# Block 0 of a three-block fp32 transformer kernel: where side loads, pool weights, bias banks and gate rows go

## The edit

The pool weights leave the ring and get a place of their own, loaded by GpSimd's queue. That queue loads rows of the bias, the router's weights, `p_2`, the constants and the pool weights in this order, behind the landing of the first unit of `w_in` (`raw_loaded[0]`); before, `p_2` and the router's weights were its first large loads. The bias product uses the two wide banks and stands between q and k. Gate rows are a product of ones with `mod_part`, with `ada_b` added on VectorE from a broadcast load; `mod_turn(2)`, `mod_turn(5)` and their columns are gone. VectorE splits the coming units before it waits for the squares of q and k, and the router's split stands behind those squares.

```diff
@@ weight_stream
-    u += [("poolw",)]
-DIRECT = ("poolw", "ba", "bp", "pproj")
+DIRECT = ("ba", "bp", "pproj")
@@ tensor
             def gate_rows(g):
-                moved(pe, "mod", 2 + 3 * g)
+                pe.wait_ge(gemv_step, 16 * (3 + 3 * g))
                 for n in range(2):
                     o = bank_open(pe, ("grow", g, n))
-                    for c in range(4):
-                        s = modc[:, (2 + 3 * g) * KD + 4 * n + c:(2 + 3 * g) * KD + 4 * n + c + 1]
-                        last = mm(o[:, c * P:(c + 1) * P], s.broadcast_to([P, P]), ident, start=True, stop=True)
-                    bank_full(last, ("grow", g, n))
+                    bank_full(mm(o[:, :], ones[:, :], mod_part[2 + 3 * g][:, n * 512:(n + 1) * 512], start=True, stop=True),
+                              ("grow", g, n))
...
             project(("in", 0), ("q", 0), ("norm", 0))
+            pe.wait_ge(loaded["relrev"], 16)
+            for n, b in ((0, X), (1, Y)):
+                o = bank_open(pe, ("bias", n), b)
+                for i in range(2):
+                    last = mm(o[:, 512 * i:512 * i + 512], anti, relrev[:, 4 * n + 2 * i:4 * n + 2 * i + 2, :], start=True, stop=True)
+                bank_full(last, ("bias", n))
             project(("in", 1), ("k", 0))
-            pe.wait_ge(loaded["relrev"], 16)
-            for n in range(4):
-                o = bank_open(pe, ("bias", n))
-                bank_full(mm(o[:, :], anti, relrev[:, 2 * n:2 * n + 2, :], start=True, stop=True), ("bias", n))
             qk_turn(0, 0)
...
-                    pw = direct(("poolw",), 4, P)
+                    pe.wait_ge(loaded["poolw"], 16)
...
-                    free_direct()
                 project(("in", 4 + j), ("gate", j))
-                if j in (0, 2):
-                    mod_turn(2 + j // 2)
+                if j == 2:
+                    mod_turn(3)
...
-                if j == 5:
-                    mod_turn(5)
@@ gpsimd
-            for l in range(2):
-                pool.dma_start(psrc[:, l], ...).then_inc(loaded["p"], 16)
-            pool.dma_start(router[:, :, :], ...).then_inc(loaded["router"], 16)
             moved(pool, "relv")
             pool.dma_start(rel_dram, relv[0:HEADS]).then_inc(rel_stored, 16)
             pool.wait_ge(rel_stored, 16)
...
+            pool.wait_ge(raw_loaded[0], 16 * 3)
             pool.dma_start(relrev, rows).then_inc(loaded["relrev"], 16)
+            pool.dma_start(router[:, :, :], ...).then_inc(loaded["router"], 16)
+            for l in range(2):
+                pool.dma_start(psrc[:, l], ...).then_inc(loaded["p"], 16)
             pool.dma_start(consts[:, C_GE:], a["shape_consts"][:, C_GE:]).then_inc(loaded["consts"], 16)
+            pool.dma_start(pool_w, a["pool_w"][0].rearrange("g c d -> c g d")).then_inc(loaded["poolw"], 16)
+            moved(pool, "score", 0, PAIRS - 1)
+            pool.dma_start(gate_row, bias_row(2)).then_inc(gate_bias, 16)
+            pool.wait_ge(*h_ready.after(1, TT - 1))
+            pool.dma_start(gate_row, bias_row(5)).then_inc(gate_bias, 16)
@@ scalar
             split_to(3)
+            qk_stats(0)
             act.wait_ge(loaded["router"], 16)
             fn(rh, router[:, :, :], ACT.Copy).then_inc(router_hi, 1)
-            qk_stats(0)
@@ vector
-            def qk_rows(l):
-                for w in range(2):
+            def qk_rows(l, ws=range(2)):
+                for w in ws:
                     for tt in range(TT):
+                        keep_ahead(dve, ("qk"[w], l, tt))
...
             split_to(3)
-            dve.wait_ge(router_hi, 1)
-            V.tensor_tensor(rl, router[:, :, :], rh.bitcast(F32), ALU.subtract).then_inc(router_lo, 1)
-            qk_rows(0)
-            for n in range(4):
+            qk_rows(0, (0,))
+            for n in range(2):
                 o = result(dve, ("bias", n))
...
+            qk_rows(0, (1,))
             qk_gains(0)
+            dve.wait_ge(router_hi, 1)
+            V.tensor_tensor(rl, router[:, :, :], rh.bitcast(F32), ALU.subtract).then_inc(router_lo, 1)
...
+            def gate_row_out(g):
+                dve.wait_ge(gate_bias, 16 * (g + 1))
+                for n in range(2):
+                    o = result(dve, ("grow", g, n))
+                    row = gate_row[:, n * 512:(n + 1) * 512]
+                    read_out(V.tensor_tensor(row, row, o[:, :], ALU.add), ("grow", g, n))
+            gate_row_out(0)
```

More of the change, by code:

```diff
@@ L245, in fused_blocks @@
         gate_a = wk(15872, TT, D)
-        mod_part = [wk({1: 16896, 3: 11776}.get(pc, 17920), D) for pc in range(6)]
+        mod_part = [wk({1: 16896, 3: 11776, 4: 5120}.get(pc, 17920), D) for pc in range(6)]
         pp = wk(ARENA - TT * D, TT, D)
+        pool_w = wk(ARENA - GROUPS * P - P, GROUPS, P)
         vrow = wk(0, NVT, P)
@@ L355, in signal @@
             return Signal(sem(name), events)
-        loaded = {k: sem(f"loaded_{k}") for k in ("ident", "consts", "x", "vrow", "rel", "relrev", "p", "router")}
+        loaded = {k: sem(f"loaded_{k}") for k in ("ident", "consts", "x", "vrow", "rel", "relrev", "p", "poolw", "router")}
         rel_stored = sem("rel_stored")
@@ L365, in fused_blocks @@
         cact_ready, gemv_step = sem("cact_ready"), sem("gemv_step")
+        gate_bias = sem("gate_bias")
         acol_ready = signal("acol_ready", [(0,), (1,)])
@@ L479, in source @@
                 return kn(a["w_in"][0], u[2], u[1])
-            if k == "poolw":
-                return a["pool_w"][0].rearrange("g c d -> c g d")
             if k in ("ba", "bp"):
@@ L797, in _ @@
                             o = bank_open(pe, ("poolF", g // 2))
-                        last = mm(o[:, (g % 2) * S:(g % 2 + 1) * S], pw[:, g, :], poolT[:, g, :], start=True, stop=True)
+                        last = mm(o[:, (g % 2) * S:(g % 2 + 1) * S], pool_w[:, g, :], poolT[:, g, :], start=True, stop=True)
                         if g % 2:
                             bank_full(last, ("poolF", g // 2))
-                    free_direct()
                 project(("in", 4 + j), ("gate", j))
-                if j in (0, 2):
-                    mod_turn(2 + j // 2)
+                if j == 2:
+                    mod_turn(3)
                 prob_turn(j)
@@ L1235, in _, with bias_row @@
         def _(pool):
+            def bias_row(pc):
+                row = a["vector_rows"][VROWS["ada_b"][0] + pc * KD:VROWS["ada_b"][0] + (pc + 1) * KD, :]
+                return bass.AP(tensor=row.tensor, offset=row.offset, ap=[[0, P], [1, D]])
             pool.dma_start(relw[0:BUCKETS, :], a["rel_bias"]).then_inc(loaded["rel"], 16)
             pool.dma_start(relsel[0:BUCKETS + 1, :], a["shape_buckets"]).then_inc(loaded["rel"], 16)
-            for l in range(2):
-                pool.dma_start(psrc[:, l], a["p_2"][l, 0].rearrange("(t p) d -> p t d", p=P)).then_inc(loaded["p"], 16)
-            pool.dma_start(router[:, :, :], a["router_w_2"][0].rearrange("(k p) e -> p k e", p=P)).then_inc(loaded["router"], 16)
             moved(pool, "relv")
@@ L1245, in _ @@
             rows = bass.AP(tensor=rel_dram.tensor, offset=rel_dram.offset, ap=[[1, P], [RELV, HEADS], [1, S]])
+            pool.wait_ge(raw_loaded[0], 16 * 3)
             pool.dma_start(relrev, rows).then_inc(loaded["relrev"], 16)
+            pool.dma_start(router[:, :, :], a["router_w_2"][0].rearrange("(k p) e -> p k e", p=P)).then_inc(loaded["router"], 16)
+            for l in range(2):
+                pool.dma_start(psrc[:, l], a["p_2"][l, 0].rearrange("(t p) d -> p t d", p=P)).then_inc(loaded["p"], 16)
             pool.dma_start(consts[:, C_GE:], a["shape_consts"][:, C_GE:]).then_inc(loaded["consts"], 16)
+            pool.dma_start(pool_w, a["pool_w"][0].rearrange("g c d -> c g d")).then_inc(loaded["poolw"], 16)
[3 more added lines that the diff above has]
+            pool.dma_start(gate_row, bias_row(5)).then_inc(gate_bias, 16)
             pool_steps = [0]
@@ L1461, in _ @@
                 fn(gate[:, :, :], gate[:, :, :], ACT.Sigmoid).then_inc(*sig_ready.mark(n))
-            for n in range(2):
-                copy_out(("grow", 0, n), gate_row[:, n * 512:(n + 1) * 512])
             for q in range(4):
@@ L1484, in _ @@
                 fn(gh[:, 2 * j:2 * j + 2, :], prod, ACT.Copy).then_inc(*turn_his.mark("g", 0, j))
-                if j == 8:
-                    for n in range(2):
-                        copy_out(("grow", 1, n), gate_row[:, n * 512:(n + 1) * 512])
             for l in (1, 2):
@@ L1723, in gemv_unit @@
                     if pc in (2, 4, 5):
-                        b, n, _ = where[("mod", {2: 0, 4: 2, 5: 4}[pc])]
+                        b, n, _ = where[{2: ("mod", 0), 4: ("poolT",), 5: ("grow", 0, 1)}[pc]]
                         dve.wait_ge(filled[b], n)
@@ L1826, in _ @@
             split_to(3)
+            qk_rows(0, (0,))
+            for n in range(2):
+                o = result(dve, ("bias", n))
+                s = o[:, :].rearrange("p (e k) -> p e k", e=4)
```

(15 more changed lines are left out.)

## The computation

```python
mod = silu(c) @ ada_w + ada_b                       # 1024 x 6144, six parts of 1024
shift1, scale1, gate1, shift2, scale2, gate2 = split(mod, 6)
h = rms_norm(x, norm1_g) * (1 + scale1) + shift1
q, k, v, p, g_attn, g_pool = split(h @ w_in)        # four parts of 512, two of 1024
attn = attention(rms_norm(q), rms_norm(k), v, bias by distance)
pool = (windowed means of p, per group, minus p) @ pool_w * pool_scale   # 4 groups of 128 x 128
merged = sigmoid(g_attn) * (attn @ w_branch_attn) + sigmoid(g_pool) * (pool @ w_branch_pool)
x = x + gate1 * (merged @ w_out)
h2 = rms_norm(x, norm2_g) * (1 + scale2) + shift2
x = x + gate2 * ((silu(conv(h2 @ w_up)[gate half]) * conv(h2 @ w_up)[value half]) @ w_down)
```

## Baseline

| | before |
|---|---|
| median of three executions | 2033.37 us (2032.70 to 2033.52) |
| profiled execution | 2036.06 us, span 2033.0 us |
| TensorE matmul busy | 1932.1 us, 95% |
| VectorE busy | 1516.2 us, 75% |
| ScalarE busy | 1239.8 us, 61% |
| chain that ended last, by engine | PE 57%, DVE 19%, DMA 14%, ACT 7%, issue 3% |
| PE busy in 0 to 50 us | 24.19 us |
| PE busy in 70 to 80 us | 4.54 us, granted clock 0.83 |
| PE busy in 120 to 140 us | 16.86 us, granted clock 0.91 |

### One profiled run, no edit

How to read it: one execution, slowest core, us unless ns; L and a number is a source line. 1 busy time by engine, 2 the same in 40 slices (tenths; PEclk the granted TensorE clock), 3 DMA queues, 4 the chain that set the end, 5 groups by cost and what they waited for, 6 DMA issues and landing times.

```text
span 2033.0 us, 24536 instructions
## 1 busy us (share of the span) xinstructions
PE 1932.1 (95%) x9797; PEld 1607.5 (79%) x9797; DVE 1516.2 (75%) x1663; ACT 1239.8 (61%) x1467; POOL 43.9 (2%) x62
## 2 busy tenths in 40 slices
PE   4889999999999999999899999999999999999998
PEld 4676899878788888787778788887788878888776
DVE  6774788656555554565589888998889889898885
ACT  3353456546644443555377777777777777777775
POOL 1000000000000000000310000000000000000100
PEclk9999999999999999999999999999999999999999
DMA  9664675575255555252299999999999999999993
GB/s 353 210 250 145 211 231 180 191 196 193 104 170 182 188 186 194 96 182 109 93 369 371 374 363 356 386 359 378 364 373 388 360 387 369 387 383 380 361 365 123
DMA packets 198714, 551.99 MB, mean 272 GB/s; under 512 B 8722, under 2 KB 44562, under 8 KB 198464
## 3 DMA queue, kind: packets, MB, share of 16 engines
q1 hardware_dynamic: 193568, 532.58, 72.0%
q0 software_dynamic: 4352, 16.52, 2.6%
q10 hardware_dynamic: 672, 1.25, 0.2%
HBM read 542.43 MB, written 12.08 MB: 273 GB/s over the span
## 4 chain that ended last, share of the span: by engine, by line
PE 57%; DVE 19%; DMA 14%; ACT 7%; issue 3%; SPq 0%; ACTq 0%; DVEq 0%
PE main L524 51%; DMA raw<-in_moe_w 12%; DVE wlo L1711 11%; ACT whi L1348 3%; PE Y L524 2%; PE X L524 2%; DMA raw<-in_w_in 1%; DVE work L1734 1%; PE Y L1051 1%; DMA raw<-in_ada_w 1%; ACT xn L1379 1%; DVE al L1702 1%; DVE gl L2170 1%; DMA raw<-in_w_out 0%; ACT gh L1609 0%
## 5 line engine op out<-in xcount | busy, mean ns | idle before, releaser
L1711 DVE TENSOR_TENSOR wlo<-raw,whi 128x1024 fp32r<-128x1024 f32 x946 | 1110.7, 1223 | 259.0 <-ACT whi L1348 255.3
L1348 ACT ACTIVATE whi<-raw 128x1024 fp32r<-128x1024 f32 x946 | 947.1, 1053 | 489.1 <-PE main L524 242.7
L524 PE MATMUL main<-whi,al 128*128 128x512 f32 x1504 | 595.7, 396 | 33.4 <-DVE wlo L1711 22.4
L524 PE MATMUL main<-whi,ah 128*128 128x512 f32 x1504 | 588.0, 391 | 0.0
L524 PE MATMUL main<-wlo,ah 128*128 128x512 f32 x1504 | 587.5, 391 | 0.0
L524 PEld LDWEIGHTS main<-whi,al 128*128 128x128 f32 x1504 | 283.5, 188 | 107.8 <-issue 26.8
L524 PEld LDWEIGHTS main<-whi,ah 128*128 128x128 f32 x1504 | 283.3, 188 | 60.1
L524 PEld LDWEIGHTS main<-wlo,ah 128*128 128x128 f32 x1504 | 283.7, 189 | 56.0
L524 PE MATMUL main<-whi,gl 128*128 128x512 f32 x560 | 219.5, 392 | 0.0
L524 PE MATMUL main<-whi,gh 128*128 128x512 f32 x560 | 218.2, 390 | 0.0
L524 PE MATMUL main<-wlo,gh 128*128 128x512 f32 x560 | 218.0, 389 | 0.0
(11 more groups left out here) (272 smaller groups left out, 1349.1 us busy)
## 6 DMA issues: line engine op xcount, KB each, us to landing
raw<-in_moe_w SPq DMA_DIRECT2D x338, 1024.0 KB, 7.3
raw<-in_dense_w SPq DMA_DIRECT2D x42, 1024.0 KB, 5.1
raw<-in_w_in SPq DMA_DIRECT2D x40, 1024.0 KB, 5.4
raw<-in_ada_w SPq DMA_DIRECT2D x24, 1024.0 KB, 7.3
raw<-in_w_up SPq DMA_DIRECT2D x22, 1024.0 KB, 5.2
raw<-in_w_down SPq DMA_DIRECT2D x11, 1024.0 KB, 4.9
raw<-in_w_o SPq DMA_DIRECT2D x8, 1024.0 KB, 5.2
raw<-in_ple_gate_w SPq DMA_DIRECT2D x8, 1024.0 KB, 5.2
```

The costliest lines, as they stand in the source:

```text
L524: ins = nc.tensor.matmul(out, lhsT, rhs, start=start, stop=stop)
L1348: fn(whi[:, s, half], raw[:, r, half], ACT.Copy).then_inc(sem, 1)
L1711: last = V.tensor_tensor(wlo[:, s, half], raw[:, r, half], whi[:, s, half].bitcast(F32), ALU.subtract)
```

## Timing with the edit

The kernel now needs 1.8% less time.

The changed kernel takes 1994.68 us (1993.55 to 1997.90) against 2033.03 us (2029.02 to 2033.52): the ratio is 0.9821, with a 95% interval of 0.9808 to 0.9834, or 33.7 to 39.0 us less. The forecast was 2015 us. The profiled execution took 1993.55 us, with a span of 1991.7 us; TensorE is busy 1922.7 us of it (97%).

What follows compares the result with a forecast made beforehand. The prediction took TensorE to set block 0's pace except where it waits. Its terms, 4.6 + 1 + 5.5 + 1 + 3 + 3.7 = 18.8 us, of which 18 were kept, gave 2015 us, 2010 to 2022 us in 8 of 10 cases.

Steps and rivals of the forecast that it cites:

- the waits named in block 0: TensorE's waits at the start, at half of the bias (5.46 us), and for the probabilities because of the ring (3.14 us).
- What follows block 0 should keep its length.: Everything behind block 0: the change acts on block 0's waits, so no gain was forecast there.
- The late side loads: Start of block 0: side loads behind w_in's first unit return VectorE's 4.57 us idle time, perhaps 1 us more.
- The bias in wide banks ahead of k: Block 0's bias: wide banks and splits in VectorE's idle time return 5.5 us, plus about 1 us of slow clock.
- The ring without the pool weights: Block 0's weight queue: without the pool weights' slot, TensorE's 3.14 us wait goes, 3 us back.
- Two column sums less: TensorE, one of them in the feed-forward part: two column sums go, 1.84 us each, 3.7 us together.
- The gate rows: Gate rows on TensorE: about the same cost in either form, so no gain.
- The 0.8 us kept back in case VectorE runs short: Held back from 18.8 us, as closely following units of ada_w and w_in may leave VectorE a little short.
- the strongest way to the other side: Side loads delay q's and k's units; TensorE waits some 8 us each for k's halves and bias rows: about 2039 us.

## Afterwards

### Why the prediction was wrong

The time fell by 33.7 to 39.0 us where 18 us were forecast. The direction, and the waits named in block 0, were right; the step that failed is the assumption, made ahead of the sum, that what follows block 0 keeps its length. In the traces block 0 gained 22.2 us, 4.2 us more than forecast, and blocks 1 and 2 gained 11.4 us for which the forecast had no term.

*"What follows block 0 should keep its length."* Wrong by 11.4 us, and this is the main cause of the miss. The diff puts one line into `qk_rows`, by which VectorE splits the coming weight units before it waits for the squares of q and k. The function has the block's number as its argument, and blocks 1 and 2 call it as well; the text ahead of the prediction took them as unchanged. In each of them TensorE waited for units that VectorE split only after the squares, 1.75 us ahead of k and 0.78 us behind it, and 1.17 us for k's rows. With the line held to block 0 in the changed kernel, block 1 took 408.51 us (408.37 us before the change, 402.66 us after) and the attention and convolution of block 2 133.83 us (133.77 and 128.13 us), and the kernel took 2007.12 us. That line alone, put into the kernel before, took it from 2030.28 to 2017.30 us, a ratio of 0.9934. In the traces it is worth 15.0 us, 3.8 us in block 0 and 11.3 us behind it, of the 33.6 us that the whole change gains in blocks 0 to 2. So VectorE's split ahead of its own wait is the largest single part of the outcome.

*The late side loads.* The forecast gave 4.6 us, and perhaps 1 us more, for holding the side loads back until the first unit of `w_in` has landed. The cause was right. With these loads early again in the changed kernel, and the pool weights with them, the first product of q came at 46.64 us instead of 42.52 us: 4.1 us. Against the kernel before it came 3.2 us earlier, although the unit was in use 8.0 us earlier (30.32 instead of 38.29 us). The term left out what comes next: in the changed kernel TensorE's own transposes, column sums and fillers fill the time from 21.89 us to the first product of q, and VectorE waited 3.14 us for the second column sum, which stood behind 44 filler transposes (their results are used by nothing) that took 7.83 us instead of 5.00 us. Another 1.5 us, by an estimate, showed up where the forecast did not look: before, TensorE waited 4.24 us ahead of q and ran the first 2.93 us of q's products at a granted clock of 0.50, and in the changed kernel it did neither. That the two add up to about the 4.6 us of the forecast is luck. On the DMA side, beside three side loads on GpSimd's queue (bias rows, constants and pool weights, of 1024, 1166 and 256 KB) the first unit of `w_in` took 12.00 us to land; without them it was issued at 24.75 us and in use at 30.32 us. This fits the Trainium skill, "DMA: Bandwidth & Descriptors", section "Queues, rings and completion order": each DMA engine takes turns between the queues that it has work for.

*The bias in wide banks ahead of k.* The forecast gave 5.5 us for the wait of half the bias and 1 us for the slow clock behind it, and named two means together: the wide banks, and the splits moved into VectorE's idle time. The wait was read rightly, and the moved splits alone remove it: with the split-ahead line as the only change, the bias still in narrow banks behind k, the wait of 5.46 us fell to 0.22 us. VectorE's late split was what held k's rows and with them k's banks. The slow clock was sized too small: behind the wait, half of the bias took 3.57 us before, and it takes 1.88 us in the changed kernel. The stretch from the first product of q to the first scores gained 8.7 us, and 5.25 us with the line alone; about 3.0 of the 3.45 us between them are the lower clock at q's first products, which ran at 0.50 for 6.07 us with the line alone. So the wide banks and the rest of the change added some 0.4 us there. What the wide banks would give without the line no run shows.

*The ring without the pool weights.* The forecast gave 3 us, the length of TensorE's wait for the probabilities. The mechanism was right: with the pool weights put back in the ring of the changed kernel, the queue stood from 85.35 to 99.87 us, TensorE waited 4.72 us for the probabilities, and block 0 became 7.2 us longer. The size was not: the term counted the wait and left out the slow round of gate columns and heads behind it. That round took 15.12 us before and 13.54 us in the changed kernel, 1.6 us; with the weights back in the ring it took 15.92 us at a granted clock of 0.84, 2.4 us. The Trainium skill, "TensorE: Matmul & The Clock Gate", Part 1, says that idle time of TensorE brings its clock down to the lower level; by that rule a wait costs more than its own length, and the trace agrees with its 2.38 us here.

*Two column sums less.* The forecast gave 1.84 us for each. The feed-forward part, which holds one of them, became 2.32 us shorter; the other is in the 5.65 us gained between the first scores and the values of round 0. The gate rows took TensorE 2.05 us before and 1.98 us in the changed kernel, about the same as forecast. No run took this part alone.

*The 0.8 us kept back in case VectorE runs short* were not needed: in the two stretches from the first scores to the values of round 3, TensorE's waits went from 6.0 us in all to 2.1 us. Nor did the side loads delay the units for q and k so far that TensorE waits for them, the strongest way to the other side in the forecast: from the first product of q to the first scores TensorE had no wait.

What is left is the expert stage, 7.7 us shorter with the end in the two traces. One and the same kernel moved by 6.6 us between executions, so how much of it belongs to the change stays open; blocks 0 to 2 with 33.6 us nearly reach the interval of 33.7 to 39.0 us without it.

### What to carry to other kernels

Before a change is priced, look for every caller of each function that it touches: a line that is worth 4 us in the stage at hand was worth 11 us in two others. Where an engine idles for a result and then does independent work while others wait for that work, put the work ahead of the wait: in blocks 1 and 2 this gave 5.7 us each and brought no new wait of TensorE. Where a wait is taken away, ask what sets the pace next; here a unit came 8.0 us earlier, and TensorE's own column sums and fillers left 3.2 us of it. And price a wait of TensorE by the next stage's length as well: here the slow clock behind a wait of 4.72 us cost another 2.4 us.

### What the hardware showed that was not expected

In the changed kernel TensorE ran its first work at half pace for longer: 11 or 12 of its instructions in each 2 us from 24 to 34 us, and 18 to 22 after that, where the kernel before reached 19 to 21 at 28 us. The granted clock reads 1.00 there, but the traces have no record of the clock before 28.14 us (before) and 34.43 us (changed), and a stretch without a record reads as full clock. The records begin with full clock at just these times, and there its instructions go from one in 213 ns to one in about 110 ns. It is so in all six traces; so the slow stretch was at the lower of the clock's two levels, 1.2 and 2.4 GHz. In the three kernels whose first transposes came at 21.7 to 21.9 us the full clock came at 33.1 to 34.4 us, and in the three where they came at 23.9 to 24.0 us it came at 27.9 to 28.1 us: work that began 2 us earlier had the full clock 5 to 6 us later. Why is not shown.

The expert stage, with the DMA engines 99% and TensorE 98% busy, took 1013.20 to 1021.39 us in the six traces. Which of the two makes that spread is not shown either.
